# Rope keys of a cache page as 32 rows of 1 KB, turned in four blocks, their squares summed by a product

## What was changed

A page's 128 rope keys of 256 B are read as 32 rows of 1 KB, four tokens in a row; four pages lie in the four groups of 32 partitions of one tile. Each of the four tokens in a row is transposed by itself into every fourth column. ScalarE now makes the squares of the transposed keys beside their copy, and TensorE sums them by a product with a column of ones; ScalarE copies that column out. A wait of ScalarE's old squares goes. To make room, one small tile of the tail shares the place of another.

```diff
-            ckv, kpe = e.sb("ckv", [P, NPG - SHARED, LAT]), e.sb("kpe", [P, NPG, ROPE])
+            ckv, kpe = e.sb("ckv", [P, NPG - SHARED, LAT]), e.sb("kpe", [P, NPG // 4, 4 * ROPE])
-            ckvT, kpeT = e.sb("ckvT", [P, 2, KL, P]), e.sb("kpeT", [ROPE, 2, P])
+            ckvT, kpeT = e.sb("ckvT", [P, 2, KL, P]), e.sb("kpeT", [ROPE, 2, 2, P])
+        square_sum = lambda odd: (psN[2][:, 264:265] if odd else psN[0][:, 392:393])
+        quad = lambda r: slice(P // 4 * (r % 4), P // 4 * (r % 4) + P // 4)
-                sp.dma_start(kpe[:, g % NPG, :], A["cache_kpe"][0, bass.ds(page, 1)].rearrange("a p c -> (a p) c")).then_inc(page_in[g % NPG // 4], 16)
+                sp.dma_start(kpe[quad(g % NPG), g % NPG // 4, :], A["cache_kpe"][0, bass.ds(page, 1)].rearrange("a (p j) c -> (a p) (j c)", j=4)).then_inc(page_in[g % NPG // 4], 16)
             def turn(g):
-                after(pe, copied, 2 * g)
+                after(pe, copied, 3 * g)
...
-                pe.transpose(psK[0:ROPE, 0:P], kpe[:, r, :], K["ident"][:, :]).then_inc(turned, 1)
+                for j in range(4):
+                    last = pe.transpose(psK[0:ROPE, j:P:4], kpe[quad(r), r // 4, j * ROPE:(j + 1) * ROPE], K["ident"][quad(r), quad(r)])
+                last.then_inc(turned, 1)
             def page_bank(g, j):
-                    pe.wait_ge(copied, 2 * g + 2)
+                    pe.wait_ge(copied, 3 * g + 3)
                 after(pe, drained, 3 * (g - 1) + j + 1)
+                if j == 2 * odd:
+                    pe.matmul(square_sum(odd), kpeT[:, g % 2, 1, :], K["ones"][0:ROPE, 0:1], start=True, stop=True)
...
-                        pe.matmul(psN[0][:, 0:QW] if not odd else psN[2][:, 256:256 + QW], kpeT[:, g % 2, :], L["q_rope"][:, b, :],
+                        pe.matmul(psN[0][:, 0:QW] if not odd else psN[2][:, 256:256 + QW], kpeT[:, g % 2, 0, :], L["q_rope"][:, b, :],
             def page_copy(g):
-                act.activation(kpeT[:, g % 2, :], psK[0:ROPE, 0:P], ACT.Copy).then_inc(copied, 1)
+                act.activation(kpeT[:, g % 2, 0, :], psK[0:ROPE, 0:P], ACT.Copy).then_inc(copied, 1)
+                act.activation(kpeT[:, g % 2, 1, :], psK[0:ROPE, 0:P], ACT.Square).then_inc(copied, 1)
             def page_squares(g, j):
-                    after(act, drained, 3 * g)
-                    act.activation(kpe_sq[:, :], kpe[:, g % NPG, :], ACT.Square, accum_out=kss[:, b % 2, t:t + 1])
...
-                    last = act.activation(raw[:, b % 2, t, :], psN[0][:, 0:QW] if not odd else psN[2][:, 256:256 + QW], ACT.Copy)
+                    act.activation(raw[:, b % 2, t, :], psN[0][:, 0:QW] if not odd else psN[2][:, 256:256 + QW], ACT.Copy)
+                    last = act.activation(kss[:, b % 2, t:t + 1], square_sum(odd), ACT.Copy)
```

More of the change, by code:

```diff
@@ L1764, in experts @@
         part_sum, share, o_raw = m.sb("part_sum", [P, H]), m.sb("share", [P, H]), m.sb("o_raw", [P, LAT])
-        newpad, sel, kpe_sq = m.sb("newpad", [P, TS, H]), m.sb("sel", [P, H]), m.sb("kpe_sq", [P, ROPE])
+        newpad, sel = m.sb("newpad", [P, TS, H]), m.sb("sel", [P, H])
         table = m.sb("table", [1, PAGES], I32)
         mine, mineT = m.sb("mine", [P, TS]), m.sb("mineT", [TS, P // TS, TS])
-        oT_s, mT_s, h2T_s = m.sb("oT_s", [P, H, WIDE]), m.sb("mT_s", [P, KD, WIDE]), m.sb("h2T_s", [P, KD, WIDE])
+        oT_s, mT_s = m.sb("oT_s", [P, H, WIDE]), m.sb("mT_s", [P, KD, WIDE])
+        h2T_s = oT_s
         ss_s, ms_s, rms_s, rstd_s = (m.sb(n, [TS, 1]) for n in ("ss_s", "ms_s", "rms_s", "rstd_s"))
@@ L1993, in _ @@
             pool.memset(newpad[:, :, :], NEG).then_inc(zeroed, 1)
-            for tile in (oT_s, mT_s, h2T_s):
+            for tile in (oT_s, mT_s):
                 pool.memset(tile[:, :, :], 0.0).then_inc(zeroed, 1)
@@ L2431, in _ @@
             dve.tensor_copy(find["count"][:, :], find["count_i"][:, :])
-            dve.wait_ge(zeroed, 5)
+            dve.wait_ge(zeroed, 4)
             dve.tensor_copy(newpad[0:TS, :, :], L["new"][:, :, :])
```

## The program it belongs to

```python
def mla_keys(ckv, kpe, w_uk, g_k):
    k_nope = jnp.einsum('...c,chd->...hd', ckv, w_uk)
    k_pe = jnp.broadcast_to(kpe[..., None, :], k_nope.shape[:-1] + (D_ROPE,))
    return rms_norm(jnp.concatenate([k_nope, k_pe], axis=-1), g_k)

def one_seq(args):                       # in mla_sample
    qi, ckv_i, kpe_i, pages = args
    ckv_all = jnp.concatenate([cache_ckv[pages].reshape(past, D_LATENT), ckv_i], axis=0)
    kpe_all = jnp.concatenate([cache_kpe[pages].reshape(past, D_ROPE), kpe_i], axis=0)
    k = mla_keys(ckv_all, kpe_all, w_uk, g_k)
    sc = jnp.einsum('qhd,khd->hqk', qi, k).astype(jnp.float32) * scale
    ...

def one_block(hb):                       # in peer_ffn: experts of 128 prompt tokens
    ...
    act = jax.nn.gelu(jnp.einsum('thkd,td->thk', u_tab[ids], hb), approximate=False)
    return jnp.einsum('thk,thkd->td', g * act, v_tab[ids])
```

## The kernel as it stood

| what | before |
|---|---|
| median of 3 runs | 2820.06 us (2816.46 to 2829.2) |
| profiled execution: its own time / its span | 2822.61 us / 2820.9 us |
| TensorE busy | 2400.5 us (85%) |
| VectorE busy | 2057.9 us (73%) |
| GpSimd busy | 1412.2 us (50%) |
| ScalarE busy | 916.3 us (32%) |
| rope loads | 128 of 32 KB, 16.6 us from issue to landing (median) |
| DMA packets | 377661, of them 48513 under 512 B |

### Profiler output for the unedited kernel

One profiled execution on the slowest core, in us unless ns is written; L12 is line 12 of the kernel. 1 busy time (PEld: TensorE's weight loads), 2 busy tenths in 40 slices (PEclk: granted clock), 3 DMA queues, 4 the chain that ended last, 5 costly groups with the idle time before them and its releaser, 6 DMA issues.

```text
span 2820.9 us, 36352 instructions
## 1 busy us (share of the span) xinstructions
PE 2400.5 (85%) x11529; PEld 1637.8 (58%) x11529; DVE 2057.9 (73%) x4017; ACT 916.3 (32%) x3611; POOL 1412.2 (50%) x1165
## 2 busy tenths in 40 slices
PE   5998997985998998586999999999999989974343
PEld 3998997873455664343666666565666656642120
DVE  3664886975460114898897988889798979897787
ACT  3431002324151002211545454544454535440110
POOL 1222222300000002676777788887788867776575
PEclk8998998997999999798999999999999999995666
DMA  6324676436005547999999999999999999999997
GB/s 198 87 72 138 198 222 164 121 83 203 15 1 175 170 137 283 374 397 381 382 353 336 396 342 396 330 400 333 397 340 399 338 388 368 338 367 358 400 343 296
DMA packets 377661, 777.11 MB, mean 275 GB/s; under 512 B 48513, under 2 KB 183426, under 8 KB 377433
## 3 DMA queue, kind: packets, MB, share of 16 engines
q0 software_dynamic: 154144, 562.17, 53.1%
q1 hardware_dynamic: 202202, 187.98, 21.0%
q10 hardware_dynamic: 21124, 24.63, 2.9%
HBM read 745.38 MB, written 29.50 MB: 275 GB/s over the span
## 4 chain that ended last, share of the span: by engine, by line
PE 22%; issue 14%; DMA 12%; DVE 8%; POOL 5%; SPq 1%; ACT 1%; POOLq 0%; DVEq 0%; ACTq 0%
PE mix_pair L2102 15%; DMA mix_u<-in_peer_u,mix_ids 7%; DVE mix_acc L2485 3%; POOL mix_v L2015 3%; DVE mix_u L2585 3%; DMA pag_kpe<-in_cache_kpe 3%; POOL mix_u L2008 2%; PE mix_pair L2117 1%; PE mix_pair L2054 1%; PE mix_pair L2086 1%; DMA chs_keys<-in_peer_keys 1%; PE mix_pair L2104 1%; PE mix_pair L2125 1%; PE mix_pair L2149 1%; DMA keep_x<-mix_sc 1%
## 5 line engine op out<-in xcount | busy, mean ns | idle before, releaser
L2102 PE MATMUL mix_pair<-pag_wx,pag_ckvT 128*128 128x384 f32 (+3 forms) x3072 | 961.8, 461 | 3.0 <-ACT mix_pair L2309 3.0
L2585 DVE CUSTOM_DVE_ANT_0 mix_u<-mix_u,mix_h 128x1024 f32<-128x1024 f32 x512 | 623.4, 1218 | 193.4 <-DMA mix_u<-in_peer_u,mix_ids 191.3
L2015 POOL DMA_INDIRECT mix_v<-in_peer_v,mix_ids x512 | 651.3, 1272 | 184.7 <-issue 162.6
L2008 POOL DMA_INDIRECT mix_u<-in_peer_u,mix_ids x512 | 605.7, 1183 | 274.2 <-issue 142.5
L2102 PEld LDWEIGHTS mix_pair<-pag_wx,pag_ckvT 128*128 128x128 f32 x3072 | 565.5, 191 | 286.4 <-issue 20.5
L2485 DVE SCALAR_TENSOR_TENSOR mix_acc<-mix_v,mix_coef,mix_acc 128x1024 f32<-128x1024 f32 x452 | 578.5, 1280 | 0.0
L2309 ACT ACTIVATE mix_pair<-mix_pair 128x128 f32<-128x128 f32 x1024 | 269.1, 263 | 368.6 <-PE mix_pair L2102 368.2
L2309 ACT ACTIVATION_READ_ACCUMULATOR mix_pair<-mix_pair 128x1 f32 x1024 | 191.2, 187 | 0.0
L1991 POOL IOTA mix_count_i<- 128x16 int32 x1 | 0.1, 135 | 375.8 <-POOLq L88 375.8
L2117 PE MATMUL mix_pair<-mix_v,mix_diag 128*128 128x512 f32 x224 | 115.4, 640 | 64.0 <-ACT mix_diag L2326 39.7
L346 PE MATMUL stp_ps<-inp_h_hi,stp_w_hi 128*128 128x260 f32 x512 | 149.0, 291 | 17.3 <-DVE stp_w_lo L340 17.3
(11 more groups left out here) (509 smaller groups left out, 4077.1 us busy)
## 6 DMA issues: line engine op xcount, KB each, us to landing
pag_ckv<-in_cache_ckv SPq DMA_DIRECT2D x88, 256.0 KB, 16.0
stp_w<-in_w_in SPq DMA_DIRECT2D x32, 512.0 KB, 4.8
mrg_w_ada<-in_w_ada SPq DMA_DIRECT2D x8, 2048.0 KB, 8.3
cnv_w<-in_w_in SPq DMA_DIRECT2D x26, 512.0 KB, 3.5
chs_wq<-in_peer_wq SPq DMA_DIRECT2D x11, 1024.0 KB
all_shared<-in_cache_ckv SPq DMA_DIRECT2D x40, 256.0 KB, 13.4
keep_proj<-stp_out ACTq DMA_DIRECT2D x32, 260.0 KB, 2.8
ada_w_ada<-in_w_ada SPq DMA_DIRECT2D x4, 2048.0 KB, 9.4
```

Of the source, the lines that this page charges most:

```text
L2008: pool.indirect_dma_start(u[:, x % UR, :], None, u_rows, bass.IndirectOffsetOnAxis(at, 0)).then_inc(u_in[x % UR], 16)
L2015: pool.indirect_dma_start(v[:, y % VR, :], None, v_rows, bass.IndirectOffsetOnAxis(at, 0)).then_inc(v_in[y % VR], 16)
L2102: last = pe.matmul(to, ckvT[:, g % 2, k, :], wx[:, k, lo:hi], start=(k == 0), stop=(k == KL - 1))
L2585: dve.tensor_tensor_reduce(u[:, r, :], u[:, r, :], h2[:, t % 2, :], 1.0, 0.0, ALU.mult, ALU.add, dots[:, t % 2, slot:slot + 1]).then_inc(u ...
```

## Timing with the edit

Change in run time: +2.3%.

The changed kernel takes 2886.49 us (median of 10 runs, 2880.49 to 2892.54) beside 2822.77 us of the kernel before on the same chips (10 runs); the ratio is 1.0227, with a 95% interval of 1.0208 to 1.0246. It is 64 us slower. The forecast was 33 us slower, so the direction was right and the size half of what came, half a microsecond outside the range.

A forecast was written before the change was run, and what follows sets the result against it. TensorE was taken to bound the page work. Adding 0.45 us a page over 128 pages gives 58 us, less 25 us of load waits: 33 us more, 2853 us, range 2826 to 2886 us.

The forecast's parts named there:

- The limit: While pages are worked, about 1,330 to 2,505 us, TensorE sets the pace: busy 147.18 of 150 us, 8.00 us a page.
- the price of a page: Work added on TensorE per page: 0.45 us, of a possible 0.16 to 0.65; 58 us (20 to 83) over 128 pages.
- 0.15 us for the transposes: Four 32-column rope transposes replace one of 0.11 us: 0.33 us more if each costs 0.11, nothing if only columns count.
- 0.30 for the product: Sum of squares on TensorE, one column with 64x128 weights in two passes, priced near the rotary product's 0.32 us.
- 25 us of the 32.8 us of waits for page loads: TensorE's waits for page loads, 18.7 us in one piece: a slower TensorE gives loads time, so about 25 us go.
- nothing changes after the last page: The part of the kernel behind the page work was taken to keep its time.
- the 58 us: Added TensorE time over 128 pages at 0.45 us a page, with 20 to 83 us as its range.
- the smaller number of packets: Rope loads lose three quarters of their packets, which can shorten TensorE's waits for page loads and little else.
- rightly left out: ScalarE swaps a Square with accumulator read for another Square and a one-column copy; it was held not the limit.

## Looking back

### Why the prediction had the direction right and half the size

**The limit was named rightly.** The prediction said that TensorE sets the pace while the pages are worked, and that the change adds to it. In the changed kernel TensorE is busy 150.00 of 150 us between 2,110 and 2,260 us, and its share of the chain that ended last goes from 22% to 44%. The line of the profile with that chain's shares by engine, before and after:

```profile
PE 22%; issue 14%; DMA 12%; DVE 8%; POOL 5%; SPq 1%; ACT 1%; POOLq 0%; DVEq 0%; ACTq 0%
```

```profile
PE 44%; DMA 7%; issue 5%; DVE 4%; POOL 1%; ACT 0%; SPq 0%; POOLq 0%; DVEq 0%; ACTq 0%
```

**The main cause of the 64 us:** on TensorE, the limit, a page of the cache takes 8.64 us in the even sequences, where the new product stands right behind the four small transposes, and 8.84 us in the odd ones, where it stands by itself between products with 128 rows of weights. It took 8.00 in both. Over 64 pages of each kind that is 64 x 0.64 + 64 x 0.84 = 95 us, of which 32 are given back (the span went from 2820.9 to 2883.4 us). With the product left out the kernel lost 23 us, with the product alone 47, and with the new load alone 7, at an unchanged 8.00 us a page.

**The step that failed is the price of a page.** The prediction priced the new instructions by their own time, 0.15 us for the transposes and 0.30 for the product, together 0.45 us a page and at most 0.65. Both prices were right: 0.13 and 0.31 were measured. What it put at nothing is what the new instructions do to the matmuls beside them, which the diff doesn't touch: the matmul in front of them holds TensorE about 0.10 us longer, and so does the pair behind them. That is 0.20 us in an even page, where transposes and product stand together and have these two sides in common, and 0.40 in an odd one, where each has its own; 0.30 on average, two thirds on top of the 0.45. So a page costs 0.74 us more on average, outside the 0.16 to 0.65 thought possible. The two parts put in singly bear this out: 8.33 us a page with the transposes and 8.51 with the product, and 0.33 + 0.51 is the 0.84 of the odd page.

In front, the traces show how: weights of 32 or 64 rows are not loaded ahead under a running matmul with 128 rows, as weights of 128 rows are, but start with their own matmul. It could have been seen in the trace before: the rotary product, the one 64-row product of a page, had its load start with it and not ahead, after 0.56 us in which the loader was free, and the pair of 392 columns ahead of it held TensorE 0.75 us (2010.14 to 2010.89), where the 22 matmuls behind it take 6.38 us (2011.21 to 2017.59) for 7,472 columns, by which that pair's 784 would take 0.67.

The run in which the product alone was put in shows the neighbour's share on an untouched instruction: the one rope transpose went from 0.11 to 0.20 us. In the run in which the product had 128 rows of weights, taken from another tile, its load came 0.32 us ahead of its matmul, the 0.10 us in front of it went, the product itself fell from 0.31 to 0.14 us, an odd page from 8.84 to 8.55 us, and the kernel took 2864.8 us. So the rows matter in front and for the product itself. Behind it 0.08 of the 0.10 us stayed; what causes that part is open.

On this, the Trainium skill's page "TensorE: Matmul & The Clock Gate", section "The mechanism" of the part on packing small matmuls, states that a weight load overlaps with matmuls in flight only when their row groups differ, and adds, of loads pulled ahead, the background weight buffer as another case. By the first rule alone no 128-row load could lie under a 128-row matmul. In the trace before one does (at 2009.92, under the transposes of the latents that start from 2009.59 on), while in these traces loads of 32 or 64 rows behind 128-row matmuls start late, after 0.17 to 0.56 us in which the loader was free; the measurement decides. The same page's section "LDWEIGHTS (loading the stationary operand)" says that a load's time goes by its columns and not its rows; the traces agree, with 186 ns for 64 rows of 128 columns and 191 ns for 128 rows (means, in the run whose product had 128 rows).

**What is given back.** The prediction let 25 us of the 32.8 us of waits for page loads go, and held that nothing changes after the last page. Those waits fell by 11.6, to 21.2 us: the longest of them, 18.7 us before and 16.0 after, stands before the first page, where a slower TensorE can't help. Only 14.1 us lay inside the page work, of which 5.2 are left. TensorE's waits for VectorE's and ScalarE's steps went too, from 12.6 to 1.8 us. The windows of the page work, from the first page to the last, before and after:

```profile
1332.00:2519.00 1187.00, 1160.05 (x4474) 730.14 (x4473) 1036.64 (x2083) 572.55 (x2968) 916.62 (x742) 0.99 0.97 365
```

```profile
1333.00:2589.00 1256.00, 1248.84 (x5117) 776.90 (x5118) 1040.70 (x2094) 577.61 (x2968) 877.03 (x750) 0.99 0.94 349
```

Idle time went from 27 to 7 us (1187 - 1160.05 and 1256 - 1248.84). The page work grew by 69 us, and the part behind it is 7.5 us shorter (2820.9 - 2519 and 2883.4 - 2589). So 95 us of longer pages, less 20 of idle time, less 7.5 behind the pages, make 67.5 us, where the span grew by 62.5; about 5 us have no name. That the 25 us forecast lie near the 27 us found here is luck: the waits for loads inside the page work gave 8.9 of them, and the rest came from other waits and from the part behind the pages, which the prediction left alone. The error that shows in the result lies in the 58 us that should have been 95.

**What the new load brought.** The prediction expected little of the smaller number of packets, and the run with the load alone bears it out: 0.2% slower (interval 0.01% to 0.39%), though TensorE's waits for page loads fell from 32.8 to 22.7 us. In the profiled executions its waits for ScalarE and VectorE while pages are worked grew from 12.6 to 23.2 us, which takes up those 10 us; why they grew isn't settled.

The Trainium skill's page "DMA: Bandwidth & Descriptors", section "Specifications", asks for transfers of at least 512 B for the full rate. The 1 KB rows did land sooner here, after 15.1 instead of 16.6 us with the new load alone, and after 14.0 us in the changed kernel beside 15.2 us with the product alone and rows of 256 B.

**ScalarE** was rightly left out: TensorE's matmuls waited 1.1 us in all for its copies of the rope keys.

### What to carry to other kernels

When TensorE is the limit, price a small matmul by the distances between starts around it, before and behind, and not by its own row alone: with fewer rows of weights than its neighbours it cost 0.3 us here and took another 0.1 us on each side; with as many rows it cost 0.14 us, and 0.08 us behind. Try small products at the row count of their neighbours, or place those with few rows next to each other: the even pages, where transposes and product stand together, took 0.20 us less than the odd ones. And look whether a load's waits set the time before making its packets larger: taking away three quarters of these packets gained nothing.

### What the runs showed of the hardware

That a product of one column got cheaper by using more rows of weights was not expected: 0.14 us with 128 rows (of another tile) between 128-row products, 0.31 us with 64 rows, two passes each. And a transpose with a quarter of the rows and a quarter of the columns is not a quarter of the work: four of them took 0.24 us where the whole one took 0.11.
